# Taking the products of constants out of TensorE's program

**Trace summary.** How to read it: one execution, slowest core, us unless ns; L and a number is a source line. 1 busy time by engine, 2 the same in 40 slices (tenths; PEclk the granted TensorE clock), 3 DMA queues, 4 the chain that set the end, 5 groups by cost and what they waited for, 6 DMA issues and landing times.

```text
span 616.9 us, 8714 instructions
## 1 busy us (share of the span) xinstructions
PE 530.1 (86%) x2922; PEld 417.9 (68%) x2922; DVE 412.7 (67%) x606; ACT 279.8 (45%) x408; POOL 190.4 (31%) x209
## 2 busy tenths in 40 slices
PE   3889999699999987998899995599999999999800
PEld 3336887599899725755688883277888888888600
DVE  3516656678710558967552658789989989899438
ACT  5306214222221125665520342158888888888400
POOL 2031042311100060000120102345887877874410
PEclk9878999799999999999799996699999999999955
DMA  9992030031353549505283534299596599997667
GB/s 328 387 314 105 0 138 12 19 123 43 130 183 142 200 128 340 207 3 213 85 352 149 226 133 175 82 364 398 179 369 242 188 362 383 366 378 266 253 256 271
DMA packets 41887, 130.98 MB, mean 212 GB/s; under 512 B 6236, under 2 KB 6252, under 8 KB 35584
## 3 DMA queue, kind: packets, MB, share of 16 engines
q1 hardware_dynamic: 32176, 109.62, 47.7%
q0 software_dynamic: 8688, 20.42, 9.3%
q10 hardware_dynamic: 992, 0.55, 0.3%
HBM read 121.35 MB, written 18.38 MB: 227 GB/s over the span
## 4 chain that ended last, share of the span: by engine, by line
PE 72%; DVE 13%; DMA 6%; ACT 3%; issue 3%; POOL 2%; ACTq 0%; SPq 0%; POOLq 0%; DVEq 0%
PE bank L1406 18%; PE bank L1408 18%; PE bank L1407 18%; PE bank L1680 3%; DMA big<-w_ada 2%; PE bank L1524 2%; PE bank L1402 2%; PE bank L1566 2%; PE bank L1614 1%; PE bank L1416 1%; PE bank L1548 1%; DVE big_r L947 1%; PE bank L1443 1%; PE bank L1538 1%; DMA big<-w_out 1%
## 5 line engine op out<-in xcount | busy, mean ns | idle before, releaser
L1406 PE MATMUL bank<-big_r 128*128 128x512 f32 (+1 forms) x264 | 100.4, 380 | 0.0
L1171 DVE TENSOR_TENSOR big_r<-big,big_r 128x2048 fp32r<-128x2048 f32 x38 | 87.5, 2305 | 5.3 <-ACT big_r L811 5.2
L811 ACT ACTIVATE big_r<-big 128x2048 fp32r (+1 forms) x38 | 72.7, 1917 | 14.8 <-issue 11.4
L1407 PE MATMUL bank<-big_r 128*128 128x512 f32 x200 | 78.4, 392 | 0.0
L1408 PE MATMUL bank<-big_r 128*128 128x512 f32 (+1 forms) x176 | 63.7, 362 | 0.0
L1408 PE MATMUL bank<-big_r,hu_r 128*128 128x512 f32 x160 | 62.9, 393 | 0.0
L1406 PEld LDWEIGHTS bank<-big_r 128*128 128x128 f32 x264 | 53.9, 204 | 7.0 <-issue 0.7
L557 POOL TENSOR_TENSOR small<-small 128x8 f32<-128x8 f32 (+1 forms) x15 | 21.5, 1431 | 89.2 <-DVE small L1005 55.3
L1407 PEld LDWEIGHTS bank<-big_r 128*128 128x128 f32 x200 | 41.8, 209 | 6.7 <-issue 0.5
L634 POOL COPY small<-small 128x1 uint32 x19 | 34.2, 1801 | 22.7 <-ACT rs L871 17.0
L947 DVE TENSOR_TENSOR big_r<-big,big_r 128x1024 fp32r<-128x1024 f32 x28 | 33.0, 1220 | 12.1 <-ACT big_r L699 12.1
(11 more groups left out here) (268 smaller groups left out, 1184.8 us busy)
## 6 DMA issues: line engine op xcount, KB each, us to landing
big<-w SPq DMA_DIRECT2D x32, 1024.0 KB, 7.9
big<-w_ada SPq DMA_DIRECT2D x12, 2048.0 KB, 15.3
hu<-w SPq DMA_DIRECT2D x16, 1024.0 KB
big<-w_in SPq DMA_DIRECT2D x5, 2048.0 KB, 9.2
big<-slot_out SPq DMA_DIRECT2D x10, 512.0 KB, 7.7
big<-w_out SPq DMA_DIRECT2D x2, 2048.0 KB, 10.2
x_rows<-big SPq DMA_DIRECT2D x5, 512.0 KB, 2.6
h_rows<-vr SPq DMA_DIRECT2D x5, 512.0 KB, 2.6
```

What stands on the lines that cost most here:

```text
L811: nc.scalar.activation(w13_hi[p][:, v, :], w13_raw(v, par), ACT.Copy).then_inc(w13_hi_ready, 1)
L1171: V.tensor_tensor(w13_lo[p][:, v, :], w13_raw(v, par), w13_hi[p][:, v, :].bitcast(F32), ALU.subtract).then_inc(w13_lo_ready, 1)
L1406: T.matmul(out, lhs[0], rhs[0], start=start, stop=False)
L1407: T.matmul(out, lhs[0], rhs[1], start=False, stop=False)
```

**Starting point.**

| | before |
|---|---|
| time, median of 3 | 618.04 us (617.87 to 622.06) |
| time of the profiled execution | 618.63 us |
| its span | 616.9 us |
| TensorE busy (matmul) | 530.1 us, 86% |
| VectorE busy | 412.7 us, 67% |
| ScalarE busy | 279.8 us, 45% |
| GpSimd busy | 190.4 us, 31% |
| mean granted TensorE clock | 0.934 |
| passes of constant products (L1402) | 42, from 18.3 to 396.6 us, 379 / 631 / 1222 ns shortest / median / longest |
| chain that ended last | TensorE 72%, VectorE 13%, DMA 6% |

**Computes.**

```python
def _trunk_layer(x, cond, attend, lp, w_router, b_router):
    ...
    sh1, sc1, g1, sh2, sc2, g2 = _adaln(cond, w_ada, b_ada)      # silu(cond) @ w_ada + b_ada, 6 * 1024 wide
    h = _rms_norm(x, norm1_w) * (1 + sc1) + sh1
    p = h @ w_in
    q, k, v, gu, gv = jnp.split(
        p, [ATTN_WIDTH, 2 * ATTN_WIDTH, 3 * ATTN_WIDTH, 3 * ATTN_WIDTH + SGU_WIDTH], axis=-1)
    ...
    a = attend(q, k, v)
    sg = _spatial_gating(gu, gv, w_sgu, b_sgu, sgu_ln_w, sgu_ln_b)
    x = x + g1 * (jnp.concatenate([a, sg], axis=-1) @ w_out)
    h2 = _rms_norm(x, norm2_w) * (1 + sc2) + sh2
    x = x + g2 * _moe(h2, w_router, b_router, w1, w3, w2)        # 16 experts, top 2 of one group of 4
    return x, k, v
```

**Change tried.** All calls of `keep_busy` are taken out, with the helper and the list of how many stand ahead of each adaLN chunk. No other instruction of any engine is changed.

```diff
-        busy_ahead = (3, 2, 1, 1)
...
-            def keep_busy(out):
-
-                T.matmul(out, ident[:], ones[:].unsqueeze(1).to_broadcast((P, out.shape[1] // P, P)), start=True, stop=True)
-
...
             for j in range(4):
-                for _ in range(busy_ahead[j]):
-                    keep_busy(banks[4][:])
                 ada(j)
                 columns(j)
-            for _ in range(3):
-                keep_busy(banks[4][:])
...
                 ins.then_inc(sgu_done, 1)
-                keep_busy(banks[7][:, 0:256] if t < TILES - 1 else banks[7][:])
-            keep_busy(banks[7][:])
...
             router(TILES - 2)
-            keep_busy(banks[7][:])
             router_T(TILES - 1)
             router(TILES - 1)
...
             ins.then_inc(inv_done, 1)
-            for _ in range(4):
-                keep_busy(banks[0][:])
```

**Predicted.** TensorE, busy 86% of the span, was taken to bound the kernel. Front -2.2, middle 0 and expert start +2.4 summed to +0.2 us on 618.0 us: 618.2 us, range 614.0 to 623.0.

**Effect.** The kernel now needs 0.61% more time.

Over 20 runs of each, the kernel without the products of constants takes 623.85 us (median, 620.53 to 626.37), the kernel before 620.83 us (616.64 to 625.08). The ratio is 1.0061, 95% interval 1.0039 to 1.0084: 3.8 us slower (0.0061 x 620.8), between 2.4 and 5.2 us. The forecast was 618.2 us and no change. The three runs that stood ahead of the prediction had a median of 618.04 us; the kernel before comes out 2.8 us higher over 20 runs, and that alone moves the time expected of any change up by as much.

The account below looks back on a forecast made before the run.

Parts of the forecast that it names:

- Middle ... about zero: Spatial gating and router: gating fillers stand in time others set, clock at 1.00; the router filler's removal saves 0.3 us; about zero.
- Gating: Spatial gating: its fillers stand in time that VectorE and the w_ada transfers set, with the clock at 1.00; about zero.
- The front: adaLN and first projection products: 3.5 us and 1.2 us gained, 2.5 us lost to half rate, 2.2 us gained in all.
- The expert start: Row transposes and first 12 expert products at half clock: 0.8 + 2.5 us, less 0.9 us of GpSimd wait, 2.4 us lost.
- The strongest way to slower: Clock falls to half as attention begins and stays down longer at the two starts: some 7 us added, 625 us.

**Why the prediction was wrong.**

The forecast was 618.2 us and no change, added up from 2.2 us gained at the front, about zero in the middle and 2.4 us lost at the start of the expert blocks. Measured: 3.8 us slower (ratio 1.0061, interval 1.0039 to 1.0084).

**The main cause.** Without the fillers TensorE's clock is at 1.2 instead of 2.4 GHz when router and expert work arrives that everything behind waits for, and what leaving out the others returns, at the front, doesn't make up for it. With the router filler alone left out, the last router products took 3.56 instead of 1.93 us and the kernel was 2.2 us slower (1.0035, 1.0009 to 1.0061). With the four fillers of the expert start alone left out, the first row transposes took 1.97 instead of 1.16 us and the products behind them 0.63 instead of 0.39 us each. By stage, over eight traces, the router stretch is 1.5 us longer without its filler (81.7 against 80.2 us) and the start of the expert blocks 1.7 us longer (12.9 against 11.3). With the fillers of both places left out together the kernel was 2.2 us slower (1.0035, 1.0004 to 1.0066); with those of the other two places, front and gating, left out together its time didn't change (0.9993, 0.9966 to 1.0020). So 2.2 of the 3.8 us are tied to router and expert start by a run of their own; the other 1.6 us lie within the intervals of these runs and are tied to no place.

**The step that failed: "Middle ... about zero".** The filler ahead of the last router transposes was counted as 0.3 us saved. It cost 1.5 us to leave out. The term had its time in it and nothing for the clock behind it. The filler itself ran at half clock (0.55 in the window from 372 to 374 us), but the clock rose during the work behind it (0.59 in the window from 374 to 376 us, 1.00 in the next), in time for the router products at 376.48. These have 16 columns each and a weight load of 128x128, and 16 of them take 1.93 us at one level and 3.57 at the other. The router products lie on the path, since VectorE makes the tables out of them while TensorE waits 6.5 us.

**Gating.** The same term counted these six fillers as free because VectorE and the w_ada transfer (a part of the adaLN weights) set that stretch. In all eight traces it was indeed the landing of that transfer that ended TensorE's wait. But it came 1.0 us later behind the first gating product in the three kernels without these fillers (16.4 against 15.4 us on the mean, and the groups don't overlap), which the forecast didn't have and no run explains. The clock behind the fillers is the other part: the 18 adaLN passes that follow took 2.76, 4.66 and 5.33 us without the fillers, but 2.76 us in two and 4.46 us in three kernels with them, so half clock there isn't theirs alone. Leaving them out cost 1.6 us by the time (interval of the ratio 0.9994 to 1.0058, so not shown by itself) and 1.7 us for the whole stage up to the output projection (mean 103.0 against 101.3 us), but there the two groups of traces overlap, and in three kernels that kept them the stage was 3.3 to 3.4 us longer than before. That they help the whole kernel is likely and isn't shown. In the two executions profiled first this stage took 104.4 instead of 99.0 us, the largest single loss there; the means over eight traces leave 1.7 of these 5.4 us.

**The front: sign right, size near, in part by luck.** Forecast 2.2 us gained, measured 1.7 us with the front alone left out (0.9972, 0.9951 to 0.9993). The terms were off by more. The fillers between the adaLN products were put at 5.5 us, from a view that was cut at its edge: it showed two of the first four passes, 1.52 us. The whole chain has

```profile
26.36 2.58 PE bank L1402 x4
```

and so 2.58 + 2.01 + 2.00 = 6.6 us. Less the 3.7 us that adaLN products at half clock were said to cost at most, 5.5 us leaves 1.8, not the 3.5 us of the forecast. Measured with the front alone left out were 3.4 us (46.99 against 50.42 us), with all four groups of adaLN products at 3.64 us. The fillers behind were to give another 1.2 us; the first projection product came 3.5 us earlier in all (50.35 against 53.89), so they gave about 0.1. The projection products at half rate, put at a loss of 2.5 us, cost 2.1. That leaves a lead of 1.5 us, as at the wait for VectorE in the key tiles, which ended at 111.97 instead of 113.44 us.

The trace after the whole change looked far better, with the eighth projection product 4.9 us earlier, and from it I expected 4 us for the front alone. Part of that lead was chance: with the same front, the kernel that left out only these fillers started its first projection product 1.9 us later than the whole change did (50.35 against 48.48 us). And in that kernel, behind the wait of 6.2 us for VectorE in the key tiles, the clock came back later: 0.54 in the window from 116 to 118 us, where it was 0.95 before, though the wait had ended 1.5 us earlier. The stage from there to the first gating product took 93.7 us instead of 92.3.

**The expert start: mechanism right, size a little high.** Forecast 2.4 us, measured 1.7 us by stage (1.1 us by time, ratio 0.9988 to 1.0049). The transposes lost 0.8 us as forecast. The first 12 products ran at half rate as forecast in two kernels, and the stage took 13.2 and 13.3 us; in a third the clock came back after eight of them, and it took 12.3 us. The wait for GpSimd behind them vanished as forecast in all three.

**The strongest way to slower came nearest.** It named a fall of the clock at the start of attention and a longer stay at half clock at the two starts, at 625 us. The fall at attention came in all three kernels without the gating fillers, but also in three that kept them, and the router, whose loss a run of its own shows, it didn't name. That the clock stood at 1.00 through this stretch in the one trace at hand was not a property of the program: in three later traces with the same instructions up to there it fell.

**The base.** 618.0 us was the median of three runs; over 20 runs the kernel before has 620.83 us. The measured ratio on 618.0 us would give 621.8 us, inside the stated range of 614 to 623; the median of 623.85 us is outside it.

The Trainium skill, "TensorE: Matmul & The Clock Gate", section "Part 1: The HAM clock gate", says that the window of the monitor which sets the clock runs freely and isn't reset when a kernel starts, so that the point of the rise varies from run to run. The traces agree: four kernels with the same instructions up to the router reach the output projection between 304.7 and 309.7 us. Behind equal waits of 6.19 us in the key tiles the clock came back at different times: from 116 to 118 us it was 0.95 before, where the wait had ended at 113.44, and 0.50 in the kernel without the gating fillers, which has the same instructions up to there and where it had ended at 113.68. The same page of the Trainium skill, section "HAM oscillation — how this bites in real kernels", says that waits between short bursts of products send TensorE back to the lower clock each time. The expert start agrees: after waits of 6.52, 4.72 and 6.39 us with little work between them, the windows there show 0.50 after the change. The router doesn't show this rule: from 367 us to its last products TensorE never waited as long as 1 us, and the clock was at 0.50 all the same.

**What stays open.** The stage means add up to +2.3 us (-2.6 + 1.7 + 1.5 + 1.7), the four single changes by time to +3.2 us (-1.7 + 1.6 + 2.2 + 1.1), the two pairs to +1.7 us, and the whole change measured +3.8 us (2.4 to 5.2). The intervals are 3 to 4 us wide, so these don't contradict each other, but whether leaving out all places costs more than their sum isn't settled. Open, too, is why the w_ada transfer lands later without the gating fillers.

**What to carry to other kernels.**

A filler has to be judged by the clock that the next work on the path finds, not by the time in which it stands nor by the clock at which it runs itself: here one filler of 1.9 us at half clock, put ahead of the last router transposes, was worth 1.5 us, while ten at the front, four of them ahead of adaLN products that would have started at once, cost 1.7 us. Put them where TensorE waits for another engine anyway and narrow or short work on the path follows, and not where the next product could run at once. And where a kernel crosses the clock's levels often, take differences of stages over several traces before you believe a few microseconds of one.

**What the hardware showed that I had not expected.**

- Products with 16 columns are about as sensitive to the clock as wide ones when each has its own 128x128 weight load: 16 of them took 1.93 us at 1.00 and 3.57 us at 0.50. Passes with 512 columns started 0.23 and 0.43 us apart.
- The clock falls although TensorE hardly waits. Before the change it stood at 1.00 until 372 us and at 0.50 from 372.5 on (0.55 in the window from 372 to 374), although TensorE was busy through all of that window. What stood ahead of the fall, from 366.5 us on, were router products with 16 columns and transposes with 128, with one wait of 0.88 us. Whether their narrowness or the wait did it, no run here tells apart.
- The same instructions took 304.7 to 309.7 us to the output projection in four traces, and the whole kernel before ran from 616.64 to 625.08 us in 20 runs. From the 24th expert product on eight traces agree within 0.5 us over 208 us.
